# First modulation split between TensorE and VectorE, first two tiles by chunks, and three loads moved up in the queue

## The diff under test

The first layer's shift stays on TensorE, with half the columns; its scale is made on VectorE, as products of rows of the transposed matrix with the conditioning broadcast to all partitions, summed along the row. Both matrices come alternately through four slots each. The first two tiles of the first pass (the context) are modulated, split and multiplied chunk by chunk, with each weight chunk used for both tiles when it is ready. The decay and lambda scalars are made at tile 4 rather than at the start. In the key pass the rows of tile L+3 are asked for ahead of the store of tile L-1, where before the rows of tile L+2 were. The q of the first own tile is asked for right behind the first head's keys, ahead of the second tile's store.

```diff
 def sp_setup(e):
+    e.dma_start(cond[:, :, :], A["cond"]).then_inc(s_c_in, 16)
+    for st in range(2):
+        e.dma_start(cond_row[:, st, :], row_broadcast(A["cond_rows"][st])).then_inc(s_c_in, 16)
     for k in range(KC):
...
+        e.dma_start(adaT[:, slot, :], A["ada_scaleT"][k]).then_inc(s_sc_in[slot], 16)
...
+        e.dma_start(ada[:, slot, :], A["ada_shift"][k]).then_inc(s_sh_in[slot], 16)
...
 def act_setup(e):
...
+    for c in range(KC):
+        e.wait_ge(s_w_first[c], 16)
+        e.activation(whi[0][:, c, :], w_first[c], ACT.Copy).then_inc(s_w_hi, 1)
+        for t in range(RAMP):
+            e.wait_ge(s_r_raw, RAMP * c + t + 1)
+            e.activation(a_hi[t][:, c, :], ramp_raw[:, t, c, :], ACT.Copy).then_inc(s_r_hi, 1)
...
+def pe_ramp_mm(e, t, c):
+    e.wait_ge(s_r_lo, RAMP * c + t + 1)
+    e.wait_ge(*weights_done(0, c))
+    for a, w in ((a_hi[t], whi[0]), (a_hi[t], wlo[0]), (a_lo[t], whi[0])):
+        for b in range(2):
+            mm = e.matmul(y_ps[t][:, b, :], a[:, c, :], w[:, c, b * HB:(b + 1) * HB], ...)
...
 def pe_setup(e):
...
+    for c in range(KC - 2):
+        for t in range(RAMP):
+            pe_ramp_mm(e, t, c)
+    for t in range(RAMP):
+        for c in (KC - 2, KC - 1):
+            pe_ramp_mm(e, t, c)
+        if t == 0:
+            pe_xT(e, 0, RAMP)
...
 def dve_setup(e, step):
...
+    for k in range(KC):
+        e.wait_ge(s_sc_in[k % ADA_SLOTS], 16 * (k // ADA_SLOTS + 1))
+        for st in range(2):
...
+            e.scalar_tensor_tensor(out=mod_prod[:, :], in0=adaT[:, k % ADA_SLOTS, :], scalar=1.0,
+                                   in1=cond_row[:, st, :], op0=ALU.mult, op1=ALU.mult,
+                                   accum_out=ada_cols[:, 0, 1, k, st:st + 1]).then_inc(s_sc_used, 1)
...
+    for c in range(KC):
+        for t in range(RAMP):
+            e.wait_ge(s_xT, t + 1)
+            e.tensor_scalar(ramp_raw[:, t, c, :], ramp_xT(t, c), scale[:, 0, c, 0:1], shift[:, 0, c, 0:1],
+                            ALU.mult, ALU.add).then_inc(s_r_raw, 1)
...
+        if c % 2 == 0:
+            first_lo(e, c)
+        for t in range(RAMP):
+            e.wait_ge(s_r_hi, RAMP * c + t + 1)
+            e.tensor_tensor(a_lo[t][:, c, :], ramp_raw[:, t, c, :], a_hi[t][:, c, :], ALU.subtract)\
+                .then_inc(s_r_lo, 1)
...
 def dve_pass(e, p, step=None):
...
-                dve_mo(e, 0, 0, 0, 0, 0)
-                first_lo(e, 0)
-                dve_lo(e, 0, 0, 0)
...
+                dve_mo(e, 0, RAMP, 1, 0, 1)
...
                     dve_main(e, p, L, i, j, first)
+                    if p == 0 and L == 0:
+                        dve_lo(e, 0, RAMP, 0)
+                    if p == 0 and L == LAM_TILE:
+                        dve_lam(e, step)
...
 def sp_pass(e, p):
...
-                    if not last:
+                    if ahead(p):
+                        if L == 0:
+                            sp_load(e, p, 2, 1, 0, False)
+                    elif not last and not (p == 0 and L == 0):
                         sp_load(e, p, L + 2, i + 1, j, False)
...
                     if is_norm(q) and not (last and j == 1):
                         sp_store_h(e, p, L + 1, 1 - j)
+                    if ahead(p) and L + 3 < nt:
+                        sp_load(e, p, L + 3, (L + 3) // 2, 1 - j, False)
...
             if p == NP_ - 2:
-                sp_att_early(e)
+                sp_att_early(e, 1)
             pairs(p, body)
             if p == NP_ - 3:
                 sp_att_early_k(e)
+                sp_att_early(e, 0)
...
-        def sp_att_early(e):
-
-            e.wait_ge(s_yst, yT_stored(base(8, keeps_T)))
+        def sp_att_early(e, t):
+
+            e.wait_ge(s_yst, yT_stored(base(6, keeps_T) + t + 1))
             e.wait_ge(*weights_done(NP_ - 2, KC - 1))
-            for u in range(Q_SLOTS):
+            for u in range(t, Q_SLOTS, QT):
                 sp_att_q(e, u)
```

More of the change, by code:

```diff
@@ L40 @@
 W_SLOTS = 3
-ADA_SLOTS = 7
+ADA_SLOTS = 4
+RAMP = 2
+LAM_TILE = 4
 Q_SLOTS = 4
@@ L220, in build @@
         setup_bufs = ExitStack()
-        ada = sb("ada", [P, ADA_SLOTS, 2 * D], at=setup_bufs)
+        ada = sb("ada", [P, ADA_SLOTS, D], at=setup_bufs)
+        adaT = sb("adaT", [P, ADA_SLOTS, D], at=setup_bufs)
+        cond_row = sb("cond_row", [P, 2, D], at=setup_bufs)
+        mod_prod = sb("mod_prod", [P, D], at=setup_bufs)
+        mod_rows = sb("mod_rows", [P, D], at=setup_bufs)
+        ramp_raw = sb("ramp_raw", [P, RAMP, KC, P], at=setup_bufs)
         lam_in = sb("lam_in", [P, 4, DH], at=setup_bufs)
         lam_prod = sb("lam_prod", [P, DH], at=setup_bufs)
+        ramp_end = nc.sbuf_bytes_remaining
         setup_bufs.close()
@@ L230, in build @@
         mid_start = nc.sbuf_bytes_remaining
+        assert ramp_end >= mid_start, "the first tiles' rows run past weight set 1"
         x_in = sb("x_in_s", [P, 2, D], at=mid)
@@ L354, in build @@
         s_const = sem("s_const")
[L355 to L358, removed]
+        s_sh_in = [sem(f"s_sh_in{j}") for j in range(ADA_SLOTS)]
+        s_shift = sem("s_shift")
+        s_sc_in = [sem(f"s_sc_in{j}") for j in range(ADA_SLOTS)]
+        s_sc_used = sem("s_sc_used")
+        s_r_raw = sem("s_r_raw")
+        s_r_hi = sem("s_r_hi")
+        s_r_lo = sem("s_r_lo")
         s_c_in = sem("s_c_in")
@@ L507, in prepared @@
             return p in (BACK + 1, NP_ - 1)
-        N_FIRST, N_MORE = 4, 6
+        N_FIRST, N_MORE = 3, 6
         w_first = [*(w_raw[:, c, :] for c in range(W_SLOTS)), t_cos[:, :], t_sin[:, :], y_out[:, 0, :], y_out[:, 1, :],
                    w_raw[:, 0, :]]
-        mod_rows = a_raw.rearrange("p j k n -> p (j k n)")[0:2, :]
-        mod_ps = ps[0:2, 0:4, :].rearrange("p b n -> p (b n)")
-        mod_cols = ps[:, 0, 0:4 * KC].rearrange("p (b s) -> p b s", s=2)
+        mod_ps = ps[0:2, 0:2, :].rearrange("p b n -> p (b n)")
@@ L518, in sp_setup @@
+        mod_cols = ps[:, 2, 0:2 * KC].rearrange("p (k s) -> p k s", s=2)
         def sp_setup(e):
[L520 to L524, removed]
+            e.dma_start(cond[:, :, :], A["cond"]).then_inc(s_c_in, 16)
+            for st in range(2):
+                e.dma_start(cond_row[:, st, :], row_broadcast(A["cond_rows"][st])).then_inc(s_c_in, 16)
@@ L525, in sp_setup @@
             for k in range(KC):
+                slot = k % ADA_SLOTS
                 if k >= ADA_SLOTS:
[L527 to L536, removed]
@@ L537, in sp_setup @@
-            sp_load(e, 0, 1, 0, 1, True)
-            for k in range(KC):
-                if k == KC - 1:
-                    e.wait_ge(*weights_done(0, 0))
-                e.dma_start(w_first[k], weight_chunk(0, k)).then_inc(s_w_first[k], 16)
-        def act_setup(e):
[L545 to L551, removed]
-            e.activation(cond_silu[:, :, :], cond[:, :, :], ACT.Silu).then_inc(s_sete, 1)
-            act_square(e, 0, 0, 0)
-            act_norm(e, 0, 0, 0)
-            e.wait_ge(s_set, 9)
+                    e.wait_ge(s_sc_used, 2 * (k - ADA_SLOTS + 1))
@@ new lines, in sp_setup @@
+                e.dma_start(adaT[:, slot, :], A["ada_scaleT"][k]).then_inc(s_sc_in[slot], 16)
+                if k >= ADA_SLOTS:
+                    e.wait_ge(s_shift, k - ADA_SLOTS + 1)
+                e.dma_start(ada[:, slot, :], A["ada_shift"][k]).then_inc(s_sh_in[slot], 16)
+                if k == 1:
+                    e.dma_start(ident[:, :], A["ident"]).then_inc(s_const, 16)
+                    e.dma_start(npre[:, :, :], A["npre"]).then_inc(s_const, 16)
+                    e.dma_start(adab[:, :, :], A["adab_cols"]).then_inc(s_const, 16)
@@ new lines, in sp_setup @@
+                if k in (2, 3):
+                    sp_load(e, 0, k - 2, 0, k - 2, True)
+            for c in range(KC):
+                if c == KC - 1:
+                    e.wait_ge(*weights_done(0, 0))
+                e.dma_start(w_first[c], weight_chunk(0, c)).then_inc(s_w_first[c], 16)
+                if c == 3:
+                    sp_load(e, 0, 2, 1, 0, False)
+            e.dma_start(own_rows[:, :], A["own_rows"]).then_inc(s_more, 16)
+            e.dma_start(lam_in[:, :, :], row_broadcast(A["diff_lambda"][0])).then_inc(s_more, 16)
@@ new lines, in sp_setup @@
+            e.dma_start(log_e[:, :, :], row_broadcast(A["ret_decay_logit"][0])).then_inc(s_more, 16)
+            e.dma_start(dec_cols[:, :], A["dec_cols"]).then_inc(s_more, 16)
+            e.dma_start(subln[:, 0, :], row_broadcast(A["diff_subln"][0])).then_inc(s_more, 16)
+            e.dma_start(npost[:, :, :], A["npost_cols"]).then_inc(s_more, 16)
+        def act_setup(e):
+            e.wait_ge(s_c_in, 48)
+            e.activation(cond_silu[:, :, :], cond[:, :, :], ACT.Silu).then_inc(s_sete, 1)
+            for st in range(2):
+                e.activation(cond_row[:, st, :], cond_row[:, st, :], ACT.Silu).then_inc(s_sete, 1)
+            for t in range(RAMP):
+                act_square(e, 0, 0, t)
+                act_norm(e, 0, t, t)
```

(126 more changed lines are left out.)

## The computation

```python
for l in range(2):
    mod   = silu(c)     @ ada_w[l] + ada_b[l]        # 1024 -> 3 x 1024
    mod_c = silu(c_ctx) @ ada_w[l] + ada_b[l]
    shift, scale, gate = split(mod, 3)               # and the same for the context
    h  = rmsnorm(x,  norm_pre[l]) * (1 + scale)   + shift
    hc = rmsnorm(xc, norm_pre[l]) * (1 + scale_c) + shift_c
    if l == 0:   # retention heads and pooling groups; starts with h @ w_in
        y, yc = even_mixer(h, hc, ...)
    else:        # differential attention: latent queries, all keys
        y, yc = odd_mixer(h, hc, ...)
    x = x + gate * rmsnorm(y, norm_post[l])
    ...
```

## The kernel as it stood

| | |
|---|---|
| time, median of 3 runs | 1789.23 us (1777.09 to 1800.69) |
| profiled execution, its own time | 1775.94 us |
| span of its slowest core | 1774.1 us (cores 1759.5 to 1774.1) |
| TensorE matmuls busy | 1694.8 us, 96% of the span |
| VectorE, ScalarE, GpSimd busy | 868.0, 550.2, 539.6 us |
| the chain that ended last, by engine | PE 80%, DMA 8%, DVE 5%, ACT 3% |

### Its profile

The page is one execution under the profiler, slowest core; times in us unless marked ns, Lnnn a source line. Parts: engine busy times, 40 slices in busy tenths (PEclk is TensorE's granted clock), DMA queues, the critical chain, the costliest instruction groups (busy, mean ns, idle before and its releaser), DMA issues.

```text
span 1774.1 us, 22142 instructions; the slowest of 8 cores (1759.5 to 1774.1 us)
## 1 busy us (share of the span) xinstructions
PE 1694.8 (96%) x8681; PEld 1417.9 (80%) x8681; DVE 868.0 (49%) x1300; ACT 550.2 (31%) x843; POOL 539.6 (30%) x471
## 2 busy tenths in 40 slices
PE   6799999999999998898999999999999999889997
PEld 1688888888788887888888888888888888678885
DVE  0655553665423333778622224656532223469982
ACT  1333322111233111223322223343311112268872
POOL 0433331111012122323234443333321111148863
PEclk9899999999999999989999999999999999989999
DMA  8454556666466656978464554666563445756631
GB/s 270 149 174 158 170 162 208 217 214 220 138 197 190 178 167 197 256 228 248 154 211 166 166 166 147 186 193 199 180 179 119 119 119 158 216 191 238 226 127 48
DMA packets 174935, 321.43 MB, mean 181 GB/s; under 512 B 13168, under 2 KB 95216, under 8 KB 173808
## 3 DMA queue, kind: packets, MB, share of 16 engines
q1 hardware_dynamic: 174256, 317.92, 57.4%
q0 software_dynamic: 576, 2.10, 0.4%
HBM read 214.59 MB, written 105.38 MB: 180 GB/s over the span
## 4 chain that ended last, share of the span: by engine, by line
PE 80%; DMA 8%; DVE 5%; ACT 3%; issue 2%; SPq 1%; POOL 1%; DVEq 0%; ACTq 0%; POOLq 0%
PE ps L1405 63%; DMA vg_in<-vg 3%; PE ps L2029 2%; DMA x_in_s<-x 2%; PE ps L2042 2%; PE ps L2030 2%; PE ps L2001 2%; PE ps L1380 2%; PE ps L578 1%; PE ps L1770 1%; ACT prob L2108 1%; PE ps L817 1%; DMA qT_lo<-yT_lo 1%; PE ps L1782 1%; PE ps L1784 1%
## 5 line engine op out<-in xcount | busy, mean ns | idle before, releaser
L1405 PE MATMUL ps<-whi,a_hi 128*128 128x512 f32 x1824 | 571.9, 395 | 9.6 <-DVE a_lo L1261 6.3
L1405 PE MATMUL ps<-wlo,a_hi 128*128 128x512 f32 x1824 | 563.5, 390 | 0.0
L1405 PE MATMUL ps<-whi,a_lo 128*128 128x512 f32 x1824 | 562.7, 390 | 0.0
L1405 PEld LDWEIGHTS ps<-wlo,a_hi 128*128 128x128 f32 x1824 | 343.3, 188 | 72.4
L1405 PEld LDWEIGHTS ps<-whi,a_lo 128*128 128x128 f32 x1824 | 343.2, 188 | 72.1
L1405 PEld LDWEIGHTS ps<-whi,a_hi 128*128 128x128 f32 x1824 | 337.2, 189 | 77.8 <-DVE a_lo L1261 5.8
L1161 ACT ACTIVATE a_hi<-a_raw 128x1024 fp32r<-128x1024 f32 x114 | 120.4, 1056 | 410.7 <-DVE a_raw L1254 225.6
L1050 POOL TENSOR_TENSOR wlo<-w_raw,whi 128x1024 fp32r<-128x1024 f32 x48 | 117.0, 2438 | 345.1 <-ACT whi L1057 345.1
L1261 DVE TENSOR_TENSOR a_lo<-a_raw,a_hi 128x1024 fp32r<-128x1024 f32 x114 | 166.3, 1459 | 89.7 <-ACT a_hi L1161 89.5
L1290 DVE COPY y_out<-ps 128x512 f32<-128x512 f32 (+1 forms) x54 | 46.9, 869 | 297.2 <-ACT y_out L1174 160.0
L1077 POOL TENSOR_TENSOR y_out<-t_cos,t_sin 128x1024 f32<-128x1024 f32 x38 | 94.9, 2499 | 217.4 <-DVE t_sin L1282 217.4
(11 more groups left out here) (183 smaller groups left out, 1857.1 us busy)
## 6 DMA issues: line engine op xcount, KB each, us to landing
a_raw<-hT SPq DMA_DIRECT2D x54, 512.0 KB, 6.2
x_in_s<-in_x_all SPq DMA_DIRECT2D x36, 512.0 KB, 5.3
hT<-a_raw SPq DMA_DIRECT2D x36, 512.0 KB, 3.4
k_st<-kT SPq DMA_DIRECT2D x16, 1152.0 KB, 10.4
w_raw<-in_od_w_in SPq DMA_DIRECT2D x32, 512.0 KB, 6.2
w_raw<-in_ev_w_in SPq DMA_DIRECT2D x20, 512.0 KB, 6.3
qk<-y_out SPq DMA_DIRECT2D x18, 512.0 KB, 4.7
vg<-y_out SPq DMA_DIRECT2D x18, 512.0 KB, 3.0
```

Of the source, the lines that this page charges most:

```text
L1405: mm = e.matmul(y_ps[j][:, b, :], a[:, k, :], w[:, k, b * HB:(b + 1) * HB], start=(k == 0 and a is a_hi[j] and w is hi), stop=(k == KC - 1 ...
```

## Timing with the edit

New time over old: 1.0084, so slower.

The changed kernel takes 1802.84 us (median of 20 runs) against 1795.93 us of the kernel before measured beside it: ratio 1.0084, interval 1.0061 to 1.0107. It is slower by 0.8%, clear of the noise, where 0.8% faster was forecast.

The account below looks back on a forecast made before the run. TensorE was taken to set the time almost everywhere, so gains come only where it idles: start 6.5, key pass 1, attention 7, sum 14.5 us off 1789. Forecast 1773 us, range 1757 to 1789.

Parts of the forecast that it names:

- Start: First pass: half the modulation's products move to VectorE, transfers bound it, and tile 2 begins near 76.5 instead of 82.9: 6.5 us gained.
- Key pass: Key pass: TensorE's waits for normalised rows are at most 1.4 us; earlier loads save 1 us.
- Attention: Start of attention: TensorE's 6.8 us wait for the first head's q nearly all saved, perhaps with a little clock: 7 us.
- The strongest way to no gain: First chunks: fed too slowly for TensorE to leave its lower clock; ramp 41 us instead of 28.5, time about 1788 us.

## Looking back

### Why the prediction was wrong

The main cause: the change moved a chain of small scalar operations (the lambda and decay terms) from the start, where ScalarE waited for them but TensorE did not, to tile 4 of the first pass (tiles counted from 0), in ScalarE's program order ahead of the normalisation that TensorE needs next. TensorE paused 7.2 us on every core; when the cores resumed, their granted clock was 0.50 for about 5 us, and some 8 us after the resumption it went to 0.81 and stayed there for 163 us. With the chain cut in three so that no engine waits for it, and all else of the change kept, the kernel took 1768.6 us, a ratio of 0.982 to the kernel before, instead of 1802.84 us, 1.008; the mean span of the eight cores was 1762.3 us instead of 1788.6, and 1767.5 before the change.

The sum from the traces: pause 7.2 us, 3.4 us of it from two small VectorE instructions that took 2.14 and 1.64 us in the new place and 0.23 and 0.16 at the start; resumption at the lower level about 2 us; 163 us at 13.66 us for a tile instead of 11.77, 163 × (1 − 11.77 / 13.66) = 22.5 us: together 32. Less the 6.6 us gained at the start that is 25, and the retention began 25.5 us later than before. The other two terms gave back 0.9 and 3.0 us (below), which leaves 21.5; the mean span grew by 21.1.

Point by point:

- *Start, 6.5 us forecast* (with half of the modulation's products on VectorE the transfers bound it, and tile 2 of the first pass begins earlier): right in the mechanism, and the number with some luck. The transfers bounded the modulation, at 345 GB/s from 20 to 44 us, and the first wide matmul came at 45.32 us (44.5 forecast). The first two tiles took 25.75 us (45.32 to 71.07) where 28.5 were forecast, since the clock cost less than the 5 us put down for it; tile 2 then waited 3.55 us for its own preparation (3.5 forecast). So it began at 74.62 (76.5 forecast, 82.9 before), 8.3 us ahead; behind that wait the clock was 0.50 from 75.5 to 78.5 us, which the forecast left out, and a tile later 6.6 us were left.
- *Key pass, 1 us forecast* (its rows are asked for earlier): right. TensorE's waits for normalised rows there fell from 1.4 to 0.5 us.
- *Attention, 7 us forecast* (the first head's q is loaded earlier, so that TensorE's wait of 6.8 us for it goes): the direction right, less than half the size. From TensorE's last matmul of the gate pass, the last projection ahead of the attention, to the first exponentials it took 12.2 us before (1541.3, which is 1548.13 less the wait of 6.80, to 1553.57) and 9.2 after (1566.2 to 1575.42): 3.0 us. The first head's q was there, and the scores came without a wait. But VectorE, which must read their maxima, stood at a clearing of a small buffer behind the stores of the *second* tile's q, 13.1 us instead of 10.3, and these stores were issued behind the loads moved ahead of them. They landed 4.7 us after TensorE's last matmul of the gate pass (1570.9 against 1566.2), where before it was 1.9 us (1543.2 against 1541.3). That the loads ahead of them are the reason is read from the order of issue; no run took them away. The step that failed in this term: taking TensorE's 6.8 us wait for q as the whole of that wait, when the exponentials had a second releaser close behind.
- *Scalar step, not in the sum*: this is the step that failed and turned the sign. The prediction listed the places where TensorE idled before and asked what the change would free; it put the move of the scalar step at nothing, without a reason, and never asked where the moved work would land. It cost about 32 us. The full diff shows the place: one stream of ScalarE with a wait for VectorE ahead of a normalisation, and VectorE's side behind a rotation that needs the whole tile.
- *The strongest way to no gain* named slow feeding of the first chunks at the lower clock. That did not happen: from 52 to 64 us TensorE was busy throughout at 1.00, against 8.89 of 12 us at 0.78 before.

The rival to the main cause, that the earlier and denser start brings the lower clock, is out by two measurements: the changed kernel without the pause ran at 1.00 from 80 us through the first pass on all cores, and the kernel before with only the scalar step moved to tile 4 showed the pause, the 163 us at 0.81, and a mean span 33.8 us longer. With the step six tiles later the stretch began six tiles later, at 198.9 us, and the time was the same as with the step at tile 4 (mean spans 1788.8 and 1788.6 us).

In the profiled runs the stretch at 0.81 stands on all eight cores behind the pause wherever it is put, and on no core of a kernel without the pause. Over all runs this holds nearly, not wholly. Every core's mean clock was at most 0.971 in the 20 runs of the changed kernel, and at least 0.980 in the four runs with the chain cut. But one run of the kernel before, which has no such pause, had two cores at 0.964 and 0.959 where cores 4 to 7 had 0.981 to 0.984; and in one run of the kernel before with the step at tile 4, two cores had 0.988 and 0.987 where the other six had 0.962 to 0.968. One stretch of 163 us at 0.81 lowers a core's mean by an estimated 0.017 (163 × 0.19 / 1790), about the size of these differences. No trace of those runs is kept, so it isn't shown that they are such stretches; if they are, the pause does not always bring one and is not alone in bringing one.

Why this pause brings the 0.81 and others do not is open. TensorE idled 6.8 us ahead of the attention in the kernel before, 7.9 us behind the first scores in the changed kernel, and a few times for 3 to 6 us at the start, with the clock at 0.50 behind it and no stretch at 0.81. Behind the pause in tile 5 the densest matmuls of the kernel resumed on all eight cores at nearly the same point, 119.03 to 121.74 us after each core's own first instruction, and at 124.38 to 129.23 us with the old start; how the cores' starts lie to each other the views don't give, and no run varied that alone.

The Trainium skill, "TensorE: Matmul & The Clock Gate", section "Seeing it yourself", has a limiter that takes a whole die to 13/16 of the clock within about 5 to 20 us of a third core's starting dense matmuls. The trace agrees with the size (0.81) and with the delay (8 us after the resumption). On whole dies it can't decide, as all eight cores show the stretch in each trace; the run above in which two cores stood apart in their mean clock (0.988 and 0.987) from the other two of their die (0.964 and 0.965) would speak against it, if that difference is such a stretch. The same section of the Trainium skill says that the limiter holds while the load lasts; here the clock was back at 1.00 after 163 us with the same load, and the kernel before ran dense matmuls on eight cores at 1.00 from 80 to 440 us, so the measurement decides.

### What to carry to other kernels

When work is moved out of a busy start, look at what stands behind it in the program order of the engine that gets it, and what that engine waits for in it: a chain of small steps between two engines is best cut, so that each part finds its input long ready. Where all cores multiply densely, a pause of TensorE can cost several times its length: 7.2 us here brought 32, though a pause of 7.9 us later in the same kernel brought no such stretch. Look at the granted clock by stretches before looking at instruction counts; a fully busy TensorE at 0.81 shows in no list of waits.

### What the runs showed of the hardware that was not expected

A granted clock of 0.81, between the two levels of 1.2 and 2.4 GHz, lasted about 163 us in each of three kernels (130.0 to 292.9, 136.1 to 299.9 and 198.9 to 361.7 us), began 7 to 9 us after TensorE had resumed from a pause of 7.2 us, and ended while the engine went on without a gap (all on each kernel's slowest core). In it a pair of 128x512 matmuls took 0.525 us from start to start instead of 0.454.

Small VectorE instructions that took 0.16 to 0.23 us at the start took 1.62 to 2.14 us in the same three kernels when they ran beside a GpSimd instruction of 2.34 us, and each ended within 0.1 us of that one's end.
